# Recurrence level products with one stationary operand for two chunks, and the forget rows drained by ScalarE

**Profiler page.** How to read it: one execution, slowest core, us unless ns; L and a number is a source line. 1 busy time by engine, 2 the same in 40 slices (tenths; PEclk the granted TensorE clock), 3 DMA queues, 4 the chain that set the end, 5 groups by cost and what they waited for, 6 DMA issues and landing times.

```text
span 2131.2 us, 20934 instructions
## 1 busy us (share of the span) xinstructions
PE 2005.0 (94%) x8488; PEld 1022.6 (48%) x8488; DVE 638.5 (30%) x1413; ACT 408.5 (19%) x807; POOL 256.9 (12%) x304
## 2 busy tenths in 40 slices
PE   8999999999999999999997898989899898979896
PEld 4588854444666544545544443434243433424333
DVE  2355542214788423241535201102020201001012
ACT  1033331115666211102221010000000010100002
POOL 3433100003566200001110000000000000000000
PEclk9999999999999999999998899999999999999999
DMA  9022230202110412311243699999999999999995
GB/s 269 3 60 60 94 134 0 79 10 79 60 40 24 177 50 99 120 40 40 74 164 125 266 426 427 428 428 428 427 428 427 427 427 428 428 427 427 428 428 221
DMA packets 100126, 486.39 MB, mean 228 GB/s; under 512 B 5855, under 2 KB 50234, under 8 KB 75968
## 3 DMA queue, kind: packets, MB, share of 16 engines
q1 hardware_dynamic: 97376, 480.79, 56.0%
q0 software_dynamic: 2368, 4.16, 0.7%
q10 hardware_dynamic: 288, 0.11, 0.0%
HBM read 482.90 MB, written 2.34 MB: 228 GB/s over the span
## 4 chain that ended last, share of the span: by engine, by line
PE 81%; DMA 12%; DVE 5%; ACT 1%; issue 1%; POOL 0%; POOLq 0%; ACTq 0%; DVEq 0%
PE bank L884 17%; PE bank L1361 13%; DMA arena<-in_w_up 12%; PE bank L876 12%; PE bank L1392 10%; PE bank L957 6%; PE bank L1312 3%; PE bank L1230 3%; PE bank L1338 2%; PE bank L981 2%; PE bank L1382 2%; PE bank L1064 1%; PE bank L1116 1%; PE bank L866 1%; PE bank L1185 1%; PE bank L999 1%
## 5 line engine op out<-in xcount | busy, mean ns | idle before, releaser
L1361 PE MATMUL bank<-arena 128*64 128x512 f32 x2048 | 468.3, 615 | 69.6 <-DMA arena<-in_w_up 69.4
L884 PE MATMUL bank<-arena 128*128 128x512 f32 x832 | 362.4, 596 | 5.1 <-issue 4.2
L1361 PEld LDWEIGHTS bank<-arena 128*64 128x64 f32 x2048 | 160.7, 142 | 374.2 <-issue 374.1
L876 PE MATMUL bank<-arena 128*128 128x512 f32 x672 | 293.3, 594 | 0.7 <-DVE arena L2036 0.6
L884 PEld LDWEIGHTS bank<-arena 128*128 128x128 f32 x832 | 157.6, 191 | 199.2 <-issue 198.0
L1392 PE MATMUL bank<-arena 128*64 128x512 f32 x960 | 215.8, 609 | 0.0
L876 PEld LDWEIGHTS bank<-arena 128*128 128x128 f32 x672 | 126.0, 190 | 154.9 <-issue 154.9
L1447 ACT ACTIVATE arena<-bank 128x512 f32<-128x512 f32 (+3 forms) x134 | 72.8, 548 | 498.1 <-PE bank L884 196.8
L2356 DVE TENSOR_TENSOR arena<-arena,bank 128x512 f32<-128x512 f32 x64 | 42.0, 684 | 414.0 <-PE bank L1338 413.4
L2371 DVE TENSOR_TENSOR arena<-bank,arena 64x512 f32<-64x512 f32 x64 | 44.5, 695 | 358.0 <-ACT arena L1675 356.4
L1675 ACT ACTIVATE arena<-bank 64x512 f32<-64x512 f32 x64 | 37.6, 588 | 553.3 <-PE bank L1361 511.2
(11 more groups left out here) (304 smaller groups left out, 1817.6 us busy)
## 6 DMA issues: line engine op xcount, KB each, us to landing
arena<-in_w_gate SPq DMA_DIRECT2D x64, 2048.0 KB, 24.6
arena<-in_w_up SPq DMA_DIRECT2D x64, 2048.0 KB, 28.5
arena<-in_w_down SPq DMA_DIRECT2D x60, 2048.0 KB, 24.1
arena<-in_att_w_in SPq DMA_DIRECT2D x24, 512.0 KB, 7.3
arena<-in_rec_w_in SPq DMA_DIRECT2D x12, 1024.0 KB, 5.5
arena<-in_ple_w_gate SPq DMA_DIRECT2D x4, 2048.0 KB, 11.5
arena<-in_w_down SPq DMA_DIRECT2D x8, 1024.0 KB, 15.5
arena<-in_w_in SPq DMA_DIRECT2D x6, 1024.0 KB, 8.3
```

What stands on the lines that cost most here:

```text
L876: mm = pe.matmul(bank[:, :], w[:, k, c:c + P], xT[:, k, :], start=(k == 0), stop=(k == KT - 1))
L884: mm = pe.matmul(bank[:, 0:n], xT[:, k, P * i:P * i + P], w[:, k, c:c + n], start=(k == 0), stop=(k == kt - 1))
L1361: mm = pe.matmul(banks[f][64 * part:64 * part + 64, :], xe[:, k, CAP * (e % 2):CAP * (e % 2) + CAP], w[:, kk, 512 * f:512 * f + 512], star ...
```

**Starting point.**

- time, median of 3 runs: 2136.32 us (2132.12 to 2140.28)
- the profiled execution: 2133.01 us, span 2131.2 us
- TensorE matmuls busy: 2005.0 us, 94%
- TensorE weight loads busy: 1022.6 us, 48%
- VectorE busy: 638.5 us, 30%
- ScalarE busy: 408.5 us, 19%
- GpSimd busy: 256.9 us, 12%
- granted TensorE clock, mean: 0.975
- the eight heads: about 534 to 716 us

**Task.**

```python
def hgrn2_mixer(u, w_in, lb, out_gain, w_out):
    proj = u @ w_in
    q, fl, inp, g = jnp.split(proj, [REC_WIDTH, 2 * REC_WIDTH, 2 * REC_WIDTH + REC_VWIDTH], axis=-1)
    lbf = lb.astype(jnp.float32)
    log_f = jnp.logaddexp(jnp.log(lbf), jnp.log1p(-lbf) + jax.nn.log_sigmoid(fl.astype(jnp.float32)))
    k = -jnp.expm1(log_f)
    ...
    def step(state, xs):
        qb, kb, gb, ib = xs
        b = jnp.cumsum(gb, axis=-2)
        diff = b[..., :, None, :] - b[..., None, :, :]
        decay = jnp.exp(jnp.where(causal[:, :, None], diff, -jnp.inf))
        scores = jnp.einsum('bhtd,bhsd,bhtsd->bhts', qb, kb, decay)
        o = scores @ ib + jnp.einsum('bhtd,bhdv->bhtv', qb * jnp.exp(b), state)
        b_last = b[..., -1:, :]
        state = jnp.exp(b_last[..., 0, :])[..., None] * state + \
            jnp.einsum('bhsd,bhsv->bhdv', kb * jnp.exp(b_last - b), ib)
        return state, o
    ...
    o = o * lax.rsqrt(jnp.mean(o * o, axis=-1, keepdims=True) + EPS) * out_gain.astype(jnp.float32)
    y = (o * jax.nn.silu(gh)).reshape(B, S, REC_VWIDTH).astype(u.dtype)
    return y @ w_out
```

**Modification.** Chunks 1 and 3 of the keys and of the recurrence's input are now held in reversed token order. In that order a position that is a right half-block in an even chunk is a left one in the odd chunk, so that the left keys of two chunks fill one stationary operand of 128 columns without zeros, and one product of 128 by 128 serves both chunks: 2 products for a level in place of 4, each with twice the moving columns. To make this order, ScalarE writes two reversed token tiles of `UT` for the input projection and a second, reversed exponential `k1r` of the keys. GpSimd works on the left keys in two pieces for a level, where it had one, and on the chunk keys in two; its clearing of `kl1` is gone. VectorE splits the diagonal drain and the chunk exponents in two and takes masks for the reversed order. Apart from this, ScalarE drains the forget rows (a copy and an absolute value), which VectorE did before.

```diff
--- before.py
+++ after.py
@@ -65,14 +65,15 @@
     slot = (np.arange(P) % CAP + 1).astype(np.float32)[:, None]
     table = np.concatenate([ident, causal, reset, window, slots, slot], axis=1)
 
-    masks = np.zeros((P, LEVELS, P // 2), np.int32)
+    masks = np.zeros((P, LEVELS, 2, P // 2), np.int32)
     for level in range(LEVELS):
         half = 1 << level
-        s = np.arange(P)
-        left = (s // half) % 2 == 0
-        block = s // (2 * half)
         t = np.arange(P // 2)
-        masks[:, level, :] = left[:, None] & (block[:, None] == (t // half)[None, :])
+        for odd in range(2):
+            s = P - 1 - r if odd else r
+            left = (s // half) % 2 == 0
+            block = s // (2 * half)
+            masks[:, level, odd, :] = left[:, None] & (block[:, None] == (t // half)[None, :])
 
     n = np.arange(T, dtype=np.float64)
     angle = 2.0 * np.pi * np.outer(n, n + 0.5) / (2 * T)
@@ -216,7 +217,7 @@
     yield from tail(0, lambda i: rows(("i1", i), "act", "act"))
 
     for tag, h in FIRST_HEADS:
-        yield (tag, h), ("dve" if tag == "f1" else "act")
+        yield (tag, h), "act"
     for h in range(RH):
         yield ("diag", h), "dve"
...
@@ -368,7 +369,10 @@
         i1 = cut(28672, TT, D)
         q1, k1, b1 = [[cut(43008 + 1024 * n + T * s, T) for s in range(2)] for n in range(3)]
         expo = [cut(20480 + 3584 * n, LEVELS, T) for n in range(2)]
-        kl1 = cut(8192, LEVELS, T)
+        kl1 = cut(8192, LEVELS, T // 2)
+        masks = cut(9984, LEVELS, P).bitcast(I32)
+        k1r = [cut(10880 + 256 * n, 2, P) for n in range(2)]
+        UTr = cut(16384, KT, 2 * P)
         sT1 = [cut(27648, TT, P), cut(28160, TT, P)]
         qd1, kd1 = cut(11776, T), cut(46080, T)
...
@@ -752,8 +754,7 @@
 
 
             pool.wait_ge(filled, nth(("i1", 3, 1)))
-            pool.memset(kl1, 0.0).then_inc(kl_zero, 1)
-            pool.wait_ge(kl_zero, 1)
+            pool.dma_start(masks, a["masks"].rearrange("p (l n) -> p l n", l=LEVELS)).then_inc(masks_loaded, 16)
 
             def decayed_levels(h):
                 e, q, k = expo[h % 2], q1[h % 2], k1[h % 2]
@@ -765,17 +766,20 @@
                     half = 1 << level
                     ev = e[:, level, :].rearrange("p (n g s) -> p n g s", g=2, s=half)
                     qv = q.rearrange("p (n g s) -> p n g s", g=2, s=half)
-                    kv = k.rearrange("p (n g s) -> p n g s", g=2, s=half)
-                    lv = kl1[:, level, :].rearrange("p (n g s) -> p n g s", g=2, s=half)
+                    split = lambda x, c: x.rearrange("p (r c n g s) -> p r c n g s", r=2, c=2, g=2, s=half)[:, :, c, :, 0, :]
+                    lv = kl1[:, level, :].rearrange("p (r n g s) -> p r n g s", r=2, g=2, s=half)
                     pool.tensor_tensor(ev[:, :, 1, :], ev[:, :, 1, :], qv[:, :, 1, :], ALU.mult
                                        ).then_inc(decayed, 1)
-                    pool.tensor_tensor(lv[:, :, 0, :], ev[:, :, 0, :], kv[:, :, 0, :], ALU.mult
+                    pool.tensor_tensor(lv[:, :, :, 0, :], split(e[:, level, :], 0), split(k, 0), ALU.mult)
+                    pool.tensor_tensor(lv[:, :, ::-1, 1, ::-1], split(e[:, level, :], 1), split(k, 1), ALU.mult
                                        ).then_inc(decayed, 1)
 
             def decayed_chunk(h):
                 pool.wait_ge(last_done, 3 * h + 3)
                 pool.tensor_tensor(qd1, qd1, q1[h % 2], ALU.mult).then_inc(decayed, 1)
-                pool.tensor_tensor(kd1[:, 0:384], kd1[:, 0:384], k1[h % 2][:, 0:384], ALU.mult).then_inc(decayed, 1)
+                kd = kd1[:, 0:384].rearrange("p (c t) -> p c t", c=3)
+                pool.tensor_tensor(kd[:, 0::2, :], kd[:, 0::2, :], k1[h % 2].rearrange("p (c t) -> p c t", c=TT)[:, 0:3:2, :], ALU.mult)
+                pool.tensor_tensor(kd[:, 1, :], kd[:, 1, :], k1r[h % 2][:, 0, :], ALU.mult).then_inc(decayed, 1)
 
             decayed_levels(0)
...
@@ -1028,7 +1032,12 @@
 
             def input_rows(i):
                 tile_done(("u", 1), i)
-                tile_rows(("i1",), ("i1",), UT, i)
+                if i % 2 == 0:
+                    tile_rows(("i1",), ("i1",), UT, i)
+                    return
+                pe.wait_ge(tile_reversed, i // 2 + 1)
+                for half in range(2):
+                    token_major(("i1", i, half), need_slab(pe, ("i1", half)), UTr, i // 2)
 
             tail(0, input_rows, drained(("o0", KT - 1)))
 
@@ -1051,8 +1060,8 @@
                 pe.wait_ge(decayed, 16 * h + 2)
                 bank = job_bank(("diag", h))
                 for c in range(TT):
-                    mm = pe.matmul(bank[:, P * c:P * c + P], k[:, P * c:P * c + P], q[:, P * c:P * c + P],
-                                   start=True, stop=True)
+                    kc = k1r[h % 2][:, c // 2, :] if c % 2 else k[:, P * c:P * c + P]
+                    mm = pe.matmul(bank[:, P * c:P * c + P], kc, q[:, P * c:P * c + P], start=True, stop=True)
                 mm.then_inc(filled, 1)
                 for level in range(LEVELS):
                     half = 1 << level
@@ -1060,9 +1069,9 @@
                     bank = job_bank(("level", h, level))
                     ev = expo[h % 2][:, level, :].rearrange("p (n g s) -> p n g s", g=2, s=half)
                     n = 64 // half
-                    for c in range(TT):
-                        mm = pe.matmul(bank[:, 64 * c:64 * c + 64], kl1[:, level, P * c:P * c + P],
-                                       ev[:, n * c:n * c + n, 1, :], start=True, stop=True)
+                    for r in range(2):
+                        mm = pe.matmul(bank[:, P * r:P * r + P], kl1[:, level, P * r:P * r + P],
+                                       ev[:, 2 * n * r:2 * n * r + 2 * n, 1, :], start=True, stop=True)
                     mm.then_inc(filled, 1)
                 pe.wait_ge(decayed, 16 * h + 16)
...
@@ -1529,7 +1538,15 @@
                 if m % 2 == 1 and ("g0", m // 2) in JOINTS:
                     joint_gate(m // 2)
             tail(0)
+            def reverse_tile(i):
+                act.wait_ge(*drained(("u", 1, i, 1)))
+                act.activation(UTr[:, :, P * (i // 2):P * (i // 2) + P], UT[:, :, P * i:P * i + P][:, :, ::-1], ACT.Identity
+                               ).then_inc(tile_reversed, 1)
+
+            reverse_tile(1)
             for i in range(TT):
+                if i == 2:
+                    reverse_tile(3)
                 for half in range(2):
                     copy(i1[:, i, 512 * half:512 * half + 512], ("i1", i, half))
 
@@ -1539,18 +1556,29 @@
             act.wait_ge(lb_act, 1)
             act.activation(lw[2], lw[2], ACT.Ln, bias=1.0).then_inc(lb_act, 1)
 
+            def forget_in(h):
+                w = fwork[h % 2]
+                if h >= 2:
+                    act.wait_ge(f_dve, 3 * (h - 2) + 2)
+                act.wait_ge(filled, nth(("f1", h)))
+                bank = led.bank(("f1", h))
+                act.activation(w[0], bank[:, :], ACT.Identity)
+                act.activation(w[1], bank[:, :], ACT.Abs).then_inc(by_act, 1)
+
             def forget_softplus(h):
                 w = fwork[h % 2]
-                act.wait_ge(f_dve, 4 * h + 1)
-                act.activation(w[1], w[1], ACT.Exp).then_inc(f_act, 1)
+                act.wait_ge(*drained(("f1", h)))
+                act.activation(w[1], w[1], ACT.Exp, scale=-1.0).then_inc(f_act, 1)
                 act.wait_ge(f_act, 6 * h + 1)
                 act.activation(w[1], w[1], ACT.Ln, bias=1.0).then_inc(f_act, 1)
 
             def forget_floor(h):
                 w = fwork[h % 2]
-                act.wait_ge(f_dve, 4 * h + 3)
+                act.wait_ge(f_dve, 3 * h + 2)
                 act.activation(w[4], w[2], ACT.Abs, bias=lw[0][:, h:h + 1]).then_inc(f_act, 1)
-                act.activation(k1[h % 2], w[3], ACT.Exp, bias=lw[3][:, h:h + 1]).then_inc(f_act, 1)
+                act.activation(k1[h % 2], w[3], ACT.Exp, bias=lw[3][:, h:h + 1])
+                act.activation(k1r[h % 2], w[3].rearrange("p (c t) -> p c t", c=TT)[:, 1::2, ::-1], ACT.Exp, bias=lw[3][:, h:h + 1]
+                               ).then_inc(f_act, 1)
                 act.wait_ge(f_act, 6 * h + 3)
                 act.activation(w[4], w[4], ACT.Exp, scale=-1.0).then_inc(f_act, 1)
                 act.wait_ge(f_act, 6 * h + 5)
@@ -1585,7 +1613,9 @@
                     act.wait_ge(head_gated, h - 2)
                 copy(gate1, ("g1", h), func=ACT.Silu)
 
+            forget_in(0)
             forget_softplus(0)
+            forget_in(1)
             forget_floor(0)
             copy(q1[0], ("q1", 0))
             level_exps(0)
@@ -1593,6 +1623,7 @@
             forget_softplus(1)
             forget_floor(1)
             copy(q1[1], ("q1", 1))
+            forget_in(2)
             for h in range(2):
                 copy(mixT[1][:, h, :], ("g1", h), func=ACT.Silu)
             for h in range(RH):
@@ -1617,6 +1648,8 @@
```

(51 more changed lines are left out.)

**Forecast.** The VectorE and ScalarE loop was taken to bound the middle heads, TensorE the first and last. Two ends at 3.2 us each plus 4.8 us for five middle heads gave 11.2 us saved: 2125 us, range 2116 to 2133.

**After the run.** The edit hardly moved the run time (-0.23%).

The changed kernel took 2131.52 us, median of 12 runs (2128.96 to 2137.79), against 2136.44 us for the kernel before, median of 12 runs. The ratio is 0.9977 with a 95% interval from 0.9967 to 0.9987, so 2.8 to 7.0 us were gained, where 11 had been forecast.

A forecast was written before the change was run, and what follows sets the result against it.

The forecast's parts named there:

- two loops run nearly level, and VectorE's is the longer one: Recurrence heads, 535 to 714 us: a gapless VectorE and ScalarE chain of 24.8 us sets the period, TensorE almost level.
- the first and the last head keep 3.2 us each: First and last recurrence heads: bound by TensorE, so each keeps the 3.2 us saved by 28 fewer level-product starts.
- the middle heads gain 0.95 us each, 4.8 us in all: Five middle heads: the VectorE and ScalarE loop loses 1.33 us and gains 0.3 and 0.1 us, leaving about 0.95 us each.
- The drain pair: VectorE steps L1978 and L1980 in each head's loop: moving them to idle ScalarE time saves 1.33 us.
- The rest of the change: Additions to each middle head's loop: the reversed exponential, estimated at 0.3 us, and the split diagonal drain, at 0.1 us.
- the sum: Recurrence stage: 3.2 us each from the first and last head plus 4.8 us from five middle heads, 11.2 us.
- GpSimd's 21 smaller pieces might slow each head: Recurrence heads: 21 reversed-pattern pieces for 14 run slowly or slow VectorE's loop, 1 us more per head, 2141 us; no chance given.

The follow-up runs named there:

- level products alone: The changed kernel with the forget drain put back on VectorE (a copy and a scalar-tensor step): 2133.4 us, ratio to before 0.9987.
- forget drain alone with the exponents cut: The kernel before, with ScalarE draining the forget rows and, from the third head, the three smallest levels of exponents left out: 2132.18 us, ratio 0.9982.

**Why the prediction was right in direction and more than twice too large.**

The main cause first. The change removes about 24 us of TensorE work from the eight heads (3.3 us of level products a head where there were 6.36 us), and only about 6 us of it, in the first and the last head, is kept. In the six middle heads, from the diagonal product of head 1 to that of head 7, the period is set by VectorE's order of work with ScalarE's steps in it, not by TensorE. These heads took 148.4 us before and 147.8 us after. Three changes of the kernel show it:

- With VectorE's two drain steps of 1.33 us a head put back into the changed kernel, the middle heads took 152.0 us, 4.2 us more, and the kernel 2133.4 us. So VectorE's work counts there.
- With three of the seven levels of exponents left out on VectorE (2.0 us a head) and ScalarE (1.3 us), the halved products were worth 16.8 us (2115.4 against 2132.2 us, both with ScalarE draining the forget rows). With these exponents in place they were worth 1.9 us (2131.5 against 2133.4 us), which is not clear of the scatter.
- With each level product issued twice in the changed kernel, the middle heads took 147.4 us. There TensorE was the limit, with an even 24.25 us a head and 0.7 us of waits in all. With half of that work it waited 13.3 us, and the heads came no sooner.

**That two loops run nearly level, and VectorE's is the longer one: right.** Draining the forget rows on ScalarE, without the new level products, moved the period at once from 24.6 us in the mean (24.2 to 25.0 us) to a constant 23.9 us, TensorE's own work, and the kernel took 2133.4 us.

**That the first and the last head keep 3.2 us each: right.** They kept 2.9 and 3.1 us, and lost both again when the products were doubled.

**That the middle heads gain 0.95 us each, 4.8 us in all: wrong, and this is the step that failed.** They gained 0.6 us. Both of its terms were mis-sized:

- The drain pair had been taken at its full 1.33 us a head, 6.7 us for five heads. Taking it off VectorE in the kernel with the new products gave 4.2 us (152.0 to 147.8 us), and in the kernel with the old ones 3.0 us (148.4 to 145.4 us), where TensorE's own work became the limit.
- The rest of the change had been taken as 0.4 us a head, 2.0 us, for the second, reversed exponential and the split drain, with TensorE's slack as harmless. Without the move of the drain it made the middle heads 3.6 us longer (148.4 to 152.0 us), and added to the kernel with the drain moved, 2.4 us (145.4 to 147.8 us).

Of the five intervals between two hand-overs from VectorE to ScalarE (L1987 in the kernel before, L2012 in the changed one), one became shorter by the full 0.93 us, from 24.76 to 23.83 us. There the path by ScalarE, from L2012 to the next VectorE step that needs its result, L2018, grew from 5.28 to 5.68 us, by 0.4 us where 0.3 us had been taken, and the rest fell from 19.48 to 18.15 us. The five together fell from 122.8 to 121.1 us. The traces show two things that the sum did not have:

- There is a second way round, through the ring of eight PSUM banks. The sixth level product of a head reuses the bank that holds the output of the head before, and VectorE frees it in the normalisation, L2092, which stands behind the fourteen exponent steps. Before, TensorE was 3 us slower and met this bank as a wait once, for 0.3 us. Faster, it met it six times, 12.2 us in all. What follows, the other levels, the keys, a projection of 7.1 us and the states, feeds VectorE before its next L2018.
- In three of the six heads TensorE ran slower after the wait. With 1.2 and 1.5 us of wait it took 9.3 us from there to the states at a granted clock of 1.00; after each of two waits of 2.1 us 10.3 us, at 0.83; after 4.1 us of wait 11.0 us, at 0.78. Together that is 3.5 us of TensorE, of which only a part reached VectorE. After the wait of 4.1 us and one of those of 2.1 us the states came late enough to hold it, 5.97 and 6.38 us from L2012 to L2018 in place of 5.68 us; after the other they did not. The Trainium skill, in "TensorE: Matmul & The Clock Gate", Part 1, says that the array's clock has two states, half and full rate, and that it is set by how busy the array has been of late; the stretches here agree, with 0.65 granted in the 2.6 us right after a wait of 2.1 us, 0.90 in the 7.7 us behind them, and 1.00 in the heads with the shorter waits.

**That GpSimd's 21 smaller pieces might slow each head: it did not come to that.** GpSimd was busy for 123.5 us in place of 108.5 us from 540 to 705 us, and with the exponents cut in the same kernel the interval at the hand-over fell to between 21.4 and 21.7 us with all of these pieces in it.

**What stays open.** The stage became 6.6 us shorter in the profiled executions and the medians differ by 4.9 us. Both lie in the interval of 2.8 to 7.0 us. The lengths of the stages come from one profile of each kernel. How the low clock, the bank and the added steps share the 4.2 us that are missing in the middle heads was not separated. With the normalisation moved ahead of most exponents, the wait for the bank fell from 12.2 to 1.3 us, but TensorE then waited 14.6 us for the diagonal drain and the kernel took 7 us more, so that the bank's own price was not measured. That this costs 7 us was explained from its trace, by ScalarE's exponentials starting only at 613.9 us, and not tested further.

**What to carry to other kernels.**

Before an engine's work is halved, take its period in the stage from the trace and find the next loop: here 23.9 us against 24.6 us, so all but the two ends was lost beforehand, and the cheap move, ScalarE draining the forget rows, that shortened the longer loop was worth as much alone (3.0 us) as the restructured products alone (3.0 us). A step taken out of that loop is worth its full time only while the loop stays the longest: 1.33 us a head gave 0.5 us with the old products and 0.7 us with the new ones. When an engine gets faster, walk the ring of banks anew: name the reader that frees the bank of each job, since the wait moves to the reader that frees its bank late, here the normalisation behind fourteen exponent steps. And an engine that now idles for 2 us between bursts can come back slower than it left, so idle time that "costs nothing" may cost what comes behind it.

**What the runs showed of the hardware that was not expected.**

- A stationary operand of 128 columns met by 128 moving columns took hardly longer than one met by 64. 56 starts took 6.45 to 6.79 us with 128 and 6.36 to 6.47 us with 64, so at most 0.121 and 0.116 us each. That is why sharing an operand halves the time of the products.
- The same gap doesn't always lower the clock. Near 104 us TensorE waits for 1.7 us in every one of the kernels, in a stage that no edit touches, and is busy for 8.29 or 8.30 of the 10 us around it. In six of the eight profiles, those of the kernel before and of the change among them, the granted clock was 1.00 there. In two, those of the level products alone and of the forget drain alone with the exponents cut, it was 0.78, and 0.93 in the 40 us behind it, and the first diagonal product started at 541.1 and 541.2 us in place of 534.9 to 535.6 us. The page of the Trainium skill named above says that the point at which the clock rises at the start of a kernel varies from run to run. Here it is a fall within the kernel that varies, and it may be a share of the scatter of 8 to 9 us between runs of one kernel.
- Most of VectorE's exponent steps of 128x256 took 0.41 us, but three of the fourteen of a head took 1.48, 0.95 and 0.67 us, from 605.17 us on, while GpSimd was at work on L779, L781 and L782 from 604.85 us on. In the kernel before, two steps took 1.50 and 1.21 us beside GpSimd's two pieces. The Trainium skill, in "SBUF — State Buffer", section "SBUF: two separate sides", says that VectorE and GpSimd share a pair of ports as an exclusive lock; the steps fit it, though no run took GpSimd's pieces away.
